# One dependency record per block and per halo unit in an encoder-layer kernel

**Profile.** The page is one execution under the profiler, slowest core; times in us unless marked ns, Lnnn a source line. Parts: engine busy times, 40 slices in busy tenths (PEclk is TensorE's granted clock), DMA queues, the critical chain, the costliest instruction groups (busy, mean ns, idle before and its releaser), DMA issues.

```text
span 11952.9 us, 178463 instructions; the slowest of 8 cores (11885.9 to 11952.9 us)
## 1 busy us (share of the span) xinstructions
PE 7511.1 (63%) x42896; PEld 4278.7 (36%) x42896; DVE 4227.5 (35%) x9863; ACT 5289.7 (44%) x12437; POOL 1374.7 (12%) x5236
## 2 busy tenths in 40 slices
PE   0466666675666667756666676666666767555545
PEld 0233333333333333333333343333333333333323
DVE  0344433334443333344443333344333332222222
ACT  0244455553444455534444455444444455333323
POOL 1111111001111110111111111011111010000010
PEclk9877777677777776777777677776666666655655
DMA  9543333333333333333333333333333333444443
GB/s 146 138 137 125 121 117 114 99 106 123 116 119 114 116 112 103 119 109 116 120 118 121 115 123 121 104 120 113 117 118 119 105 94 102 141 136 118 140 149 120
DMA packets 782443, 1423.58 MB, mean 119 GB/s; under 512 B 300528, under 2 KB 483056, under 8 KB 719488
## 3 DMA queue, kind: packets, MB, share of 16 engines
q1 hardware_dynamic: 723056, 1384.97, 36.6%
q0 software_dynamic: 58384, 27.20, 2.0%
HBM read 1263.57 MB, written 175.53 MB: 120 GB/s over the span
## 4 chain that ended last, share of the span: by engine, by line
PE 46%; DMA 18%; DVE 12%; issue 10%; ACT 8%; SPq 2%; POOL 2%; DVEq 1%; ACTq 0%; POOLq 0%
PE bank L492 10%; PE bank L952 9%; PE bank L636 8%; PE bank L667 8%; PE bank L1001 5%; PE bank L482 5%; DMA wslot_front<-ws_dv 2%; DMA KATp<-kvK 2%; SPq L126 2%; ACT ub L960 2%; DMA wslot_front<-ws_dq 2%; DMA wslot<-ws_dn 2%; ACT zb L964 1%; DMA y_p<-ybuf 1%; DVE zb L966 1%
## 5 line engine op out<-in xcount | busy, mean ns | idle before, releaser
L952 PE MATMUL bank<-T,wslot 128*128 128x256 bf16 (+1 forms) x12672 | 1734.6, 303 | 682.9 <-DMA wslot<-ws_up 223.8
L952 PEld LDWEIGHTS bank<-T,wslot 128*128 128x128 bf16 x12672 | 1299.3, 112 | 1124.9 <-issue 810.3
L646 ACT ACTIVATE PT<-bank,bias 128x256 bf16<-128x256 f32 (+3 forms) x2848 | 1218.7, 429 | 524.0 <-PE bank L636 455.5
L966 DVE SCALAR_TENSOR_TENSOR zb<-ub,cw,zb 128x256 f32<-128x256 f32 (+1 forms) x1584 | 730.8, 461 | 1560.2 <-ACT zb L964 1539.9
L482 PE MATMUL bank<-ident,xs 128*128 128x128 f32 (+1 forms) x1632 | 318.6, 367 | 1320.7 <-DVE xs L538 857.9
L960 ACT COPY ub<-bank 128x256 f32<-128x256 f32 (+1 forms) x1584 | 556.9, 352 | 1236.2 <-PE bank L952 872.6
L492 PE MATMUL bank<-wslot_front,T8f 128*128 128x512 bf16 (+2 forms) x2720 | 682.7, 409 | 619.7 <-DMA wslot_front<-ws_dq 287.8
L641 ACT ACTIVATE PT<-bank 128x256 bf16<-128x256 f32 (+2 forms) x2848 | 815.7, 343 | 458.1 <-PE bank L636 212.3
L961 POOL COPY halo<-ub 128x2 f32<-128x2 f32 x1584 | 404.2, 255 | 4726.6 <-ACT ub L960 4724.2
L964 ACT ACTIVATE zb<-bank,cb,cw 128x256 f32<-128x256 f32 (+1 forms) x1584 | 861.4, 544 | 151.8 <-ACT ub L960 4.9
L650 POOL TENSOR_TENSOR PT<-PT,diag 128x128 bf16<-128x128 bf16 (+1 forms) x1056 | 432.9, 425 | 4164.6 <-ACT PT L641 2469.0
(11 more groups left out here) (173 smaller groups left out, 9266.2 us busy)
## 6 DMA issues: line engine op xcount, KB each, us to landing
wslot<-ws_up SPq DMA_DIRECT2D x792, 512.0 KB, 4.1
wslot<-ws_dn SPq DMA_DIRECT2D x180, 1024.0 KB, 6.6
wslot<-ws_wo SPq DMA_DIRECT2D x74, 1024.0 KB, 7.0
wslot<-ws_gt SPq DMA_DIRECT2D x72, 1024.0 KB, 5.2
KATp<-kvK SPq DMA_DIRECT2D x288, 192.0 KB, 2.9
wslot_front<-ws_in SPq DMA_DIRECT2D x37, 1088.0 KB, 5.1
VAp<-kvVA SPq DMA_DIRECT2D x288, 130.0 KB, 2.7
VBp<-kvVB SPq DMA_DIRECT2D x576, 64.5 KB, 2.3
```

The lines of the kernel that those rows point to most:

```text
L646: e.activation(out=o, in_=i, func=AF.Exp, scale=SC_B, bias=bb), reads=[bk.buf, bias_t.buf], writes=[pt.buf])
L952: e.matmul(out=o, lhsT=l, rhs=r, start=a, stop=z), reads=[st_w.buf] + T8b[0:nb], writes=[bk.buf])
L966: e.scalar_tensor_tensor(out=o, in0=i, scalar=w, in1=o, op0=ALU.mult, op1=ALU.add), reads=[u.buf, cw.buf], writes=[z.buf])
```

**Timings so far.**

| what | value |
|---|---|
| time, median of 2 | 11927.42 us (11917.87 to 11936.96) |
| time of the profiled execution | 11954.53 us |
| its span on the slowest core (core 1) | 11952.9 us |
| TensorE busy | 7511.1 us, 63% |
| ScalarE busy | 5289.7 us, 44% |
| VectorE busy | 4227.5 us, 35% |
| GpSimd busy | 1374.7 us, 12% |
| granted TensorE clock, median of cores 0 to 3 and of 4 to 7 | 0.702 and 0.714 |

**Computes.**

```python
proj = x @ w_in
c_q, c_kv = _rms(proj[..., :256], g_cq), _rms(proj[..., 256:512], g_ckv)
q = c_q @ w_uq; k_nope = c_kv @ w_uk; v_a = c_kv @ w_uv
...
h = _ln(ALPHA * x + mix @ w_o, ln1_g, ln1_b)
u = h @ w_up                                  # 2 * 2816 columns
up = concatenate([conv_state, u], 1)          # two rows of halo in front
z = conv_b + sum(up[:, j:j + s] * conv_w[j] for j in range(3))
g, v = z[..., :2816], z[..., 2816:]
f = (gelu(g) * v) @ w_down
h = _ln(ALPHA * h + f, ln2_g, ln2_b)
y = h + sigmoid(h @ w_ple_gate + b) * (p @ w_ple_proj)
```

**Modification.** The records `halo.buf`, `ckvT.buf`, `cqT.buf` and `pT.buf` are replaced by one record for each halo unit or block of tokens. The records of the scratch outputs `junk` and `junk2` are no longer named as written by the statistics on ScalarE. No instruction on data is added, taken away, moved to another engine or put in another order; only the waits attached to them differ.

```diff
+    cqTb = [Buf("cqT0"), Buf("cqT1")]
+    ckvTb = [Buf("ckvT0"), Buf("ckvT1")]
+    pTb = [Buf("pT0"), Buf("pT1")]
+    haloB = [Buf(f"halo{u_}") for u_ in range(2 * NCH)]
...
     def rms_stat(nt, src_ap, n, src_bufs, st, col):
         fw.op("act", ...,
-              reads=src_bufs, writes=[junk.buf, st.buf])
+              reads=src_bufs, writes=[st.buf])
...
     def layernorm(items, g, b):
-        ... func=AF.Identity, accum_out=s[0:nt, 0:1]), reads=x_bufs, writes=[jk[i % 2].buf, st.buf]))
-        ... func=AF.Square, accum_out=s[0:nt, 1:2]), reads=x_bufs, writes=[jk[i % 2].buf, st.buf]))
+        ... func=AF.Identity, accum_out=s[0:nt, 0:1]), reads=x_bufs, writes=[st.buf]))
+        ... func=AF.Square, accum_out=s[0:nt, 1:2]), reads=x_bufs, writes=[st.buf]))
...
     def build_kv(kvc, blocks, srcs):
-            tr_group([...], [ckv.buf], ckvT.ap[:, :, off:off + nt], [ckvT.buf], nt, 128)
+            tr_group([...], [ckv.buf], ckvT.ap[:, :, off:off + nt], [ckvTb[b]], nt, 128)
...
-            bk = mm_tok(nt, ..., 512, [ckvT.buf, w_uk.buf])
+            bk = mm_tok(nt, ..., 512, [ckvTb[b], w_uk.buf])
...
-            bk = mm_tok(nt, ..., 512, [ckvT.buf, w_uv.buf])
+            bk = mm_tok(nt, ..., 512, [ckvTb[b], w_uv.buf])
...
     def back(tile, pull):
-            fw.op("pool", lambda e: e.memset(halo.ap, 0.0), writes=[halo.buf])
+            fw.op("pool", lambda e: e.memset(halo.ap, 0.0), writes=haloB)
...
-                copy(halo.ap[:, pc * 8:pc * 8 + nu, :], ..., reads=[bkh.buf], writes=[halo.buf])
+                copy(halo.ap[:, pc * 8:pc * 8 + nu, :], ..., reads=[bkh.buf], writes=haloB[pc * 8:pc * 8 + nu])
...
-                fw.op("pool", lambda e, o=ucol[:, 0:2], i=halo.ap[:, ui, :]: e.tensor_copy(out=o, in_=i), reads=[halo.buf], writes=[u.buf])
+                fw.op("pool", lambda e, o=ucol[:, 0:2], i=halo.ap[:, ui, :]: e.tensor_copy(out=o, in_=i), reads=[haloB[ui]], writes=[u.buf])
                 fw.op("act", lambda e, o=ucol[:, 2:W2], i=bk.ap[:, hf * 256:hf * 256 + ntok]: e.copy(out=o, in_=i), reads=[bk.buf], writes=[u.buf])
-                fw.op("pool", lambda e, o=halo.ap[:, ui, :], i=ucol[:, ntok:W2]: e.tensor_copy(out=o, in_=i), reads=[u.buf], writes=[halo.buf])
+                fw.op("pool", lambda e, o=halo.ap[:, ui, :], i=ucol[:, ntok:W2]: e.tensor_copy(out=o, in_=i), reads=[u.buf], writes=[haloB[ui]])
...
```

More of the change, by code:

```diff
@@ L527, in stage @@
                 fn(i, nt, x_ap, sts[i], sts[i].ap, [xb_])
-        stage(lambda i, nt, x, st, s, x_bufs: fw.op("act", lambda e: e.activation(out=jk[i % 2].ap[0:nt, :], in_=x, func=AF.Identity, accum_out=s[0:nt, 0:1]), reads=x_bufs, writes=[jk[i % 2].buf, st.buf]))
-        stage(lambda i, nt, x, st, s, x_bufs: fw.op("act", lambda e: e.activation(out=jk[i % 2].ap[0:nt, :], in_=x, func=AF.Square, accum_out=s[0:nt, 1:2]), reads=x_bufs, writes=[jk[i % 2].buf, st.buf]))
+        stage(lambda i, nt, x, st, s, x_bufs: fw.op("act", lambda e: e.activation(out=jk[i % 2].ap[0:nt, :], in_=x, func=AF.Identity, accum_out=s[0:nt, 0:1]), reads=x_bufs, writes=[st.buf]))
+        stage(lambda i, nt, x, st, s, x_bufs: fw.op("act", lambda e: e.activation(out=jk[i % 2].ap[0:nt, :], in_=x, func=AF.Square, accum_out=s[0:nt, 1:2]), reads=x_bufs, writes=[st.buf]))
         stage(lambda i, nt, x, st, s, x_bufs: fw.op("dve", lambda e: e.tensor_scalar(out=s[0:nt, 2:3], in0=s[0:nt, 0:1], scalar1=1.0 / D, scalar2=None, op0=ALU.mult), writes=[st.buf]))
@@ L547, in build_kv @@
             ckv = srcs[b][0]
-            tr_group([ckv.ap[0:nt, kc * 128:(kc + 1) * 128] for kc in range(2)], [ckv.buf], ckvT.ap[:, :, off:off + nt], [ckvT.buf], nt, 128)
+            tr_group([ckv.ap[0:nt, kc * 128:(kc + 1) * 128] for kc in range(2)], [ckv.buf], ckvT.ap[:, :, off:off + nt], [ckvTb[b]], nt, 128)
             dv = srcs[b][3]
@@ L559, in build_kv @@
             kA3 = kA.ap.rearrange("p (h d) -> p h d", h=H_A)
-            bk = mm_tok(nt, lambda kc: ckvT.ap[:, kc, off:off + nt], 2, lambda kc: w_uk.ap[:, kc, :], 512, [ckvT.buf, w_uk.buf])
+            bk = mm_tok(nt, lambda kc: ckvT.ap[:, kc, off:off + nt], 2, lambda kc: w_uk.ap[:, kc, :], 512, [ckvTb[b], w_uk.buf])
             copy(kA3[0:nt, :, 0:64], bk.ap[0:nt, :].rearrange("p (h d) -> p h d", h=H_A), reads=[bk.buf], writes=[kA.buf])
@@ L565, in build_kv @@
         for b, (off, nt) in B_:
-            bk = mm_tok(nt, lambda kc: ckvT.ap[:, kc, off:off + nt], 2, lambda kc: w_uv.ap[:, kc, :], 512, [ckvT.buf, w_uv.buf])
+            bk = mm_tok(nt, lambda kc: ckvT.ap[:, kc, off:off + nt], 2, lambda kc: w_uv.ap[:, kc, :], 512, [ckvTb[b], w_uv.buf])
             copy(VA4[0:nt, b, :, 0:64], bk.ap[0:nt, :].rearrange("p (h d) -> p h d", h=H_A), reads=[bk.buf], writes=[kvc["VA"].buf])
@@ L853, in front @@
                 for b, (off, nt) in B_:
-                    tr_group([cq_f[b].ap[0:nt, kc * 128:(kc + 1) * 128] for kc in range(2)], [cq_f[b].buf], cqT.ap[:, :, off:off + nt], [cqT.buf], nt, 128)
+                    tr_group([cq_f[b].ap[0:nt, kc * 128:(kc + 1) * 128] for kc in range(2)], [cq_f[b].buf], cqT.ap[:, :, off:off + nt], [cqTb[b]], nt, 128)
                 yield
@@ L860, in front @@
             for (c0, ncol) in ((0, 512), (512, 256)):
-                bk = mm_tok(nt, lambda kc: cqT.ap[:, kc, off:off + nt], 2, lambda kc: w_uq.ap[:, kc, c0:c0 + ncol], ncol, [cqT.buf, w_uq.buf])
+                bk = mm_tok(nt, lambda kc: cqT.ap[:, kc, off:off + nt], 2, lambda kc: w_uq.ap[:, kc, c0:c0 + ncol], ncol, [cqTb[b], w_uq.buf])
                 copy(q_f[b].ap[0:nt, c0:c0 + ncol], bk.ap[0:nt, 0:ncol], reads=[bk.buf], writes=[q_f[b].buf])
@@ L943, in back @@
                           reads=[junk_f.buf, ident.buf], writes=[bkh.buf])
-                copy(halo.ap[:, pc * 8:pc * 8 + nu, :], bkh.ap[:, 0:nu * 2].rearrange("p (u t) -> p u t", t=2), reads=[bkh.buf], writes=[halo.buf])
+                copy(halo.ap[:, pc * 8:pc * 8 + nu, :], bkh.ap[:, 0:nu * 2].rearrange("p (u t) -> p u t", t=2), reads=[bkh.buf], writes=haloB[pc * 8:pc * 8 + nu])
         for c in range(NCH):
@@ L987, in back @@
                         fw.op("pe", lambda e, o=bkh.ap[0:2, ul * 128:(ul + 1) * 128], i=halo.ap[:, u_, :]: e.transpose(out=o, in_=i, identity=ident.ap),
-                              reads=[halo.buf, ident.buf], writes=[bkh.buf])
+                              reads=[haloB[u_], ident.buf], writes=[bkh.buf])
                     copy(junk_f.ap[0:2, hb2 * 512:hb2 * 512 + n4 * 128], bkh.ap[0:2, 0:n4 * 128], reads=[bkh.buf], writes=[junk_f.buf])
@@ L1014, in back @@
                          T8.ap[:, g4 * 4:g4 * 4 + 4, off:off + nt], [T8b[b]], nt, 128)
-            tr_group([p_f[b].ap[0:nt, kc * 128:(kc + 1) * 128] for kc in range(2)], [p_f[b].buf], pT.ap[:, :, off:off + nt], [pT.buf], nt, 128)
+            tr_group([p_f[b].ap[0:nt, kc * 128:(kc + 1) * 128] for kc in range(2)], [p_f[b].buf], pT.ap[:, :, off:off + nt], [pTb[b]], nt, 128)
         gts = {}
@@ L1029, in back @@
             for b, (off, nt) in enumerate(blocks):
-                bk = mm_tok(nt, lambda kc: pT.ap[:, kc, off:off + nt], 2, lambda kc: wv[:, kc, 0:512], 512, [pT.buf, st_w.buf])
+                bk = mm_tok(nt, lambda kc: pT.ap[:, kc, off:off + nt], 2, lambda kc: wv[:, kc, 0:512], 512, [pTb[b], st_w.buf])
                 gt = gts[(i, b)]
```

**Forecast.** The chain of waits was put at 46% TensorE and 18% DMA. Halo reads gave 40 us, the ckvT, cqT and pT split 5 us, junk records nothing: 45 us, 0.4%, so 11882 us, range 11810 to 11940 us.

**Effect.** Run time went down by 0.66%.

| what | before | after |
|---|---|---|
| time, median of all executions | 12036.5 us (36) | 11961.42 us (37) |
| lowest and highest | 11917.87, 12131.75 us | 11853.41, 12066.21 us |
| ratio of after to before | | 0.9934, 95% interval 0.9905 to 0.9963 |
| span of the profiled core | 11952.9 us | 11846.8 us |
| granted TensorE clock in it, cores 0 to 3 and 4 to 7 | 0.702, 0.714 | 0.714, 0.715 |

The kernel became 0.66% faster. The ratio leaves out slow executions, in which one die ran far behind the other, so it is not exactly the quotient of the two medians. The busy times of ScalarE and VectorE are nearly the same, so waits went, not work; the trace has 1604 instructions fewer, 1527 of them GpSimd's waits on semaphores (there are 1584 halo reads). TensorE's busy time differs because the two profiled cores, 1 before and 5 after, had different granted clocks: core 5 had 7421.7 us before.

A forecast was written before the change was run, and what follows sets the result against it.

The forecast's parts named there:

- only a chain through ScalarE matters: Chain of waits: 46% through TensorE, 18% DMA, 8% ScalarE, 2% GpSimd, so most of the kernel cannot notice.
- What one read gains: GpSimd's halo read after its own save: of 0.19 us, 0.06 to 0.1 us of gap stays, about 0.1 us goes.
- remaining gap: Between two GpSimd copies, save then halo read: 0.06 to 0.1 us estimated to stay without the semaphore wait.
- What share of it reaches the end: Of 81 us earlier on ScalarE, half, 40 us: where TensorE waits for ScalarE's tap, and in the last chunks.
- first factor: About 0.1 us gained per halo read, times ScalarE's 810 waits for one: 81 us.
- its second: The part of ScalarE's 81 us taken to lie on the path: half, 40 us.
- The other records: Split of ckvT, cqT and pT: 5 us, as halves are mostly written long before they are read.
- The junk records: Scratch outputs of ScalarE's statistics: no gain, because the statistics record still chains the same ScalarE instructions.
- The level of the time: Time of the whole kernel: 11882 us, with 11810 to 11940 us as the range.
- The way to the other side: Earlier halo reads meet VectorE's taps; GpSimd's copies take 0.34 us, not 0.18; ScalarE waits as before; near 11950 us.

**Why the prediction was right in its mechanism and wrong in its size and its level.**

**The main cause.** The 44 halo units shared one dependency record, so GpSimd's read of one unit waited for its own save of another unit to complete. Without that wait the read starts 0.12 us after the save and not 0.38 us or more, and ScalarE's next copy waits 26.9 us for it in all and not 250.5 us. What follows compares undisturbed dies, those with a granted clock of 0.71 or more. With the halo record alone split, they gained 52.8 us; with all other records split and the halo left as it was, 1.6 us, which cannot be told from nothing; the whole change gained 68.1 us, on a second chip. When two small GpSimd copies made the read late again (0.36 us after the save) with no wait put back, the gain was gone (8.2 us more than before). So it is the lateness of the halo read, and the single halo record that caused it.

**That only a chain through ScalarE matters: right.** The prediction said that most of the kernel cannot notice, that the gain comes through the bank that ScalarE's first tap holds, and that it is well under 2%. TensorE's waits for ScalarE's first tap and Gelu fell by 42 to 75 us on the four cores of an undisturbed die, and the time by 0.66%. The first tap was not the larger part, though: on the core with 75 us, 34 us went in waits for the first tap, and 41 us in waits for the Gelu, which the prediction did not name.

**What one read gains: too small.** The prediction took 0.1 us per read, from the 0.19 us of idle time in the row less an estimated remaining gap. From start to start it was 0.25 us: typically 0.38 us before, 0.12 us after. No run shows the remaining gap of 0.06 to 0.1 us that the prediction estimated: the read now starts before the save has ended. A row's idle time counts from the end of one instruction to the start of the next and cannot show such an overlap. The Trainium skill, "GPSIMD Engine Reference", section 2.1 "Instruction dispatch", says that completion holds back what waits on an instruction's semaphore, not the next GpSimd instruction; the trace agrees, with 0.12 us from start to start of copies that take 0.18 us. The Trainium skill, "Perfetto Trace Analysis", section "GPSIMD Engine Instruction", advises to time GpSimd by start-to-start spacing. The trace agrees: the idle time shows 0.19 us, the spacing shrank by 0.25 us.

**What share of it reaches the end: too large.** The prediction took 81 us off ScalarE's waits and half of that as gain. ScalarE's wait for the read fell by 223.6 us, and about 30% of that (68.1 us, on the second chip) became time. The rest came back as other waits of ScalarE. On one core of an undisturbed die, 99.9 us of it came back as the Gelu's wait for VectorE's last tap (296.3 to 396.2 us), and 64.4 us as the copy's wait for TensorE's matmul (854.3 to 918.7 us). Nor does a read gain by being ever earlier: ScalarE's own copy and first tap fill 1.11 us per half, and with one small GpSimd copy put ahead of each read, so that it starts about 0.26 us after the save, the kernel still kept 52.8 of the 68.1 us. The two errors pulled in opposite directions: 45 us was forecast where 68.1 us were measured on undisturbed dies, and 0.66% by the ratio. That the forecast came this near is partly luck, since its first factor was short by more than half and its second too large.

**The other records: not refuted.** 5 us were forecast for the records per block, and with them and the junk records alone 1.6 us were measured, with an interval from 11.4 us less to 5.4 us more. That allows 5 us, and it allows nothing; whether they gain more once the halo record is split stays open. The junk records give nothing by the code, since the statistics record still orders the same instructions.

**The level of the time: wrong, and this step put the time outside the range.** The predicted 11882 us is 11927.42 us less 45 us, and the range up to 11940 us hangs on the same start: two executions of the kernel before, 19 us apart. Both were among the seven of its 36 executions that stayed under 11940 us, and its median over all is 12036.5 us; the changed kernel's 11961.42 us lies outside the range, although the ratio 0.9934 applied to the 11927.42 us would be 11849 us and inside it. The granted clock is the likely reason: over the 76 die spans of the changed kernel a clock lower by 0.01 went with about 45 us more, and its undisturbed dies alone have a median of 11839 us. The clocks of the 36 executions before are not on record. Part of the spread was in the first profile already: its two dies had granted clocks of 0.702 and 0.714 and spans of 11945.5 and 11894.0 us. The range left that out.

**The way to the other side: seen, but it did not cancel the gain.** The prediction feared that an earlier read would meet VectorE's taps more often and take longer. It does. These are the two GpSimd copies after the change (line, operation, tiles, count, busy us, mean ns, idle before):

```profile
L963 POOL COPY ub<-halo 128x2 f32<-128x2 f32 x1584 | 417.8, 264 | 108.2 <-ACT halo L291 52.0 <-DVE halo L293 51.6 <-issue 3.5
L965 POOL COPY halo<-ub 128x2 f32<-128x2 f32 x1584 | 314.7, 199 | 5042.8 <-ACT ub L964 5040.0 <-ACT zb L968 2.8
```

The read's mean rose from 206 to 264 ns, but the save's fell from 255 to 199 ns, and the two together took 730.0 us before and 732.5 us after. Of the 485 reads over 0.25 us, 463 are now those of the first half of a chunk, which ScalarE does not yet need: it waited for such a read only twice.

**What to carry to other kernels.**

A record that covers more than one independent unit cost time here where its false wait sat in a loop that crosses engines: save, read, ScalarE's copy. Splitting the records of the projections' inputs, whose halves are mostly written long before they are read, brought nothing that could be measured (1.6 us). To size such a change, take the distance from start to start of the two instructions (0.38 us here, 0.12 us without the wait), and then look at what the engine behind them does in the meantime: half of that lateness, hidden behind ScalarE's own work, cost only 15 of 68 us. Then ask which wait comes next on that engine, because here it took back most of what was gained. With a granted clock that differs from run to run, compare dies at the same clock, and do not take the spread of two executions for that of the kernel.

**What the runs showed of the hardware.**

Two GpSimd copies of 128x2 elements with no wait between them start 0.12 us apart (the middle value of the trace after the change) although each takes 0.18 us, and with a wait on the engine's own semaphore they start 0.38 us apart. That wait therefore costs about 0.25 us here, where the profile's row shows 0.19 us of idle time.

The same small copy took at most 0.19 us when it started with VectorE idle (1435 of these copies before the change). All 694 copies over 0.25 us of that trace, and all but one of the 578 after the change, started while a VectorE instruction was running; the longest took 0.51 us. Here the earlier reads moved that cost from one of the two copies to the other without changing its sum (730.0 and 732.5 us).

The granted clock goes with more time than this change gains. In 29 executions of the kernel before on one chip, the dies' granted clocks lay between 0.656 and 0.715, and a fall of 0.01 went with about 44 us more span, by a straight line through the 58 die spans. What sets the clock of a die in an execution was not examined.
